# Two attention mixers on one core: the products with the values move ahead of the next step's transposes

## The chip, the cores and the metric

The kernel runs on one core of one Trainium2 chip. The metric is device time in microseconds (us) for one execution of the whole kernel, as the median over runs. The engines are TensorE (PE in the profile, with its weight loads shown apart as PEld), VectorE (DVE), ScalarE (ACT), GpSimd (POOL) and SyncE (SP, which issues most DMAs).

## The reference, cut to what matters

A two-layer encoder over 1024 tokens of width 1024. Each layer has an attention mixer, a layer norm, a mixture of 32 experts and another layer norm. Only the two mixers matter here.

```python
def ab_mixer(x, w_in, w_out, sinks, t5_bias):          # layer 0
    proj = x @ w_in
    qa, ka, va, qb, kb, vb = jnp.split(proj, splits, axis=-1)
    ya = swa_sink_attention(qa, ka, va, sinks, t5_bias)  # softmax over 128 frames, 8 heads
    yb = stick_breaking_attention(qb, kb, vb)            # causal, no softmax, 8 heads
    return jnp.concatenate([ya, yb], axis=-1) @ w_out

def c_mixer(x, w_in, w_out, rel_table):                # layer 1
    q, k, v = jnp.split(x @ w_in, 3, axis=-1)
    y = chunk_band_attention(q, k, v, rel_table)         # softmax over own chunk + 8 before, 16 heads
    return y @ w_out

# in each of them, for a block of queries of one head:
#   scores = q @ k.T ; p = probabilities of the scores ; out = p @ v
```

## The kernel before, in words

**Tiling.** Heads are worked in pairs: the two heads of a pair sit in partitions 0 to 63 and 64 to 127. A step `s` is one block of 128 queries (`t` = 0 to 7) of one pair, so each layer has 8 pairs x 8 = 64 steps. In layer 0 pairs 0 to 3 are of kind "a" (softmax, up to 2 blocks of 128 keys) and pairs 4 to 7 of kind "b" (stick breaking, `t` + 1 blocks). In layer 1 all pairs are of kind "c" (softmax, up to 5 blocks).

**What a step does.** Per step, for each head `h` of the pair:

- TensorE makes the scores (`scores`, L676: 6 or 12 matmuls in float32r on 64 x 128 tiles of the array, profile form `64*128`).
- Softmax: VectorE adds the bias (`lower`, L897), ScalarE takes the exponential (`soft`, L799), VectorE multiplies by the reciprocal sum (`scale`, L914). Stick breaking: ScalarE takes a sigmoid (`sigmoid`, L810), VectorE scans it (`product`, L926). Both give `p_ready`.
- TensorE transposes the probabilities 128 x 128 at a time (`turn`, L688, form `128*128`): the "low" turn takes up to four key blocks, the "high" turn those above four, through the same PSUM bank of that head. After each turn the bank is copied to SBUF (`keep_turned`, L751): low turns by ScalarE, high turns by VectorE in softmax steps and by ScalarE in stick-breaking steps; the copy gives `t_copied`.
- TensorE multiplies with the values (`apply`, L710: two instructions for each matmul, four per key block, form `128*64`). Four steps share one PSUM bank, which VectorE copies out after every fourth step (`keep_y`, L935 or L940).

**Projections.** Queries, keys and values of the next pair are projected in between, in pieces of 12 matmuls (`project`, L657, form `128*128`, 512 columns). Each step has a list of pieces in two places: `plan.pieces[s][0]` in front of the low turns, `plan.pieces[s][1]` between low and high turns. Pairs 0 and 1 of layer 0 have one piece in front of the low turns in every step, pairs 2 and 3 in every second step (even `t`); pairs 4 to 6 of layer 0 and 0 to 6 of layer 1 have one in front in every step and a second one behind the low turns from `t` = 4 on; the last pair of each layer has none. That makes 102 steps with s > 0 that have a piece in front of the low turns: 15 + 8 + 24 in layer 0 and 55 in layer 1. In the first step of a pair that brings values of its own, the values are transposed too (`turn_values`, L697, copied at L791).

**Order.** Nothing reorders the instructions: each engine runs its own hand-written list, and semaphores tie the lists together. TensorE's list per step is: scores of step s + 1, pieces in front, low turns of s, (turns of the values), pieces behind, high turns of s, products of s - 1.

**Waits of the products.** `apply(s)` waits until all turns of step s are copied (`t_copied` of both heads), and in every fourth step (`t` = 0 or 4) until VectorE has copied out the PSUM bank (`y_kept`). The low turn of s waits for the probabilities (`p_ready`) and for the copy of the previous turn of its head; the high turn waits for the copy of the low turn. `scores(s + 1)` waits until the scores of s have been read (`s_read`). VectorE's list per step is: `lower` or `product` of s + 1, parts of projections (L360, L860, L871), `scale` of s + 1, copies of high turns, more parts of projections, and in every fourth step `keep_y(s - 1)`. ScalarE's list per step is: exponential or sigmoid of s + 1, parts of projections, copies of low turns, copies of the values, high turns (stick breaking only), more parts.

Of the kernel before, what the change touches and what calls it, by code (L numbers as in the profile page):

```python
# [194 lines left out]
def build(nc, x, ab_w_in, ab_w_out, ab_sinks, t5_bias, c_w_in, c_w_out, c_rel_bias, ln_gain, ln_bias,  # L195
          moe_w_group, moe_b_group, moe_w_router, moe_b_router, moe_w_gate, moe_w_up, moe_w_down, out):
    ctx = ExitStack()
    with ctx:
# [22 lines left out]
        def bank(b, n=1):  # L221
            return psum[:, b * BANK:(b + n) * BANK]
# [286 lines left out]
        def attention(layer, lead):  # L509
# [14 lines left out]
            def w_slot(i):  # L524
                return i if i < plan.first else i % 2
# [51 lines left out]
            def need(eng, sem, n):  # L577

                if n > 0:
                    eng.wait_ge(sem, n)  # L580
# [23 lines left out]
            def high(pair, t):  # L604
                return pair.blocks[t] > 4

            def job_bank(i, g):
                return bank(6 + plan.nth[i, g] % 2 if i < plan.first else B_PROJ)

            def half_cols(g):  # L610
                return slice(g * BANK, (g + 1) * BANK)
# [30 lines left out]
            def _(pe):  # L642
                def project(i, g, part):

                    steps = ((w_hi[w_slot(i)], x_hi), (w_hi[w_slot(i)], x_lo), (w_lo[w_slot(i)], x_hi))
                    for a in range(12 * part, 12 * part + 12):
                        k, c = a // CH, a % CH
                        if a == 0:
                            n = plan.nth[i, g]
                            need(pe, proj_kept, n - (1 if n <= 2 * plan.first else 0))  # L650
                            need(pe, hi_ready, i + 1 - lead.early)
                            if i == 0 and g == 0:
                                lead.half_ready(pe)
                        if k == 2 and c == 0:
                            need(pe, lo_ready, i + 1 - lead.early)
                        w, xs = steps[k]
                        mm = pe.matmul(job_bank(i, g), w[:, c * P:(c + 1) * P], xs[:, c, half_cols(g)],  # L657
                                       start=(a == 0), stop=(a == 23))
                    if part == 1:
                        mm.then_inc(proj_done, 1)  # L660

                def scores(s):
                    pair, t = plan.at(s)
                    if t == 0:
                        pe.wait_ge(proj_kept, plan.needed(pair.n))
                    for h in range(2):
                        need(pe, s_read[h], s)
                    b, kv, k0 = pair.n % 2, pair.kv, pair.key0(t)
                    places = [score_pieces(pair, t, h) for h in range(2)]
                    done = [None, None]  # L670
                    for a, w in places[0][1]:
                        for k, (qs, ks) in enumerate(((q_hi, k_hi), (q_lo, k_hi), (q_hi, k_lo))):
                            for h in range(2):
                                own = slice(DH * h, DH * (h + 1))
                                at = places[h][0] + a
                                done[h] = pe.matmul(psum[:, at:at + w], qs[b][own, t * P:(t + 1) * P],  # L676
                                                    ks[kv][own, k0 + a:k0 + a + w], start=(k == 0), stop=(k == 2))
                    for h in range(2):
                        done[h].then_inc(s_ready[h], 1)

                def turn(s, h, what):
                    pair, t = plan.at(s)
                    g = 0 if what == "low" else 1
                    if what == "low":
                        pe.wait_ge(p_ready[h], s + 1)
                    need(pe, t_copied[h], plan.group[s][what])
                    for b in range(4 * g, min(pair.blocks[t], 4 * g + 4)):
                        mm = pe.transpose(bank(B_TURN + h)[:, (b - 4 * g) * P:(b - 4 * g + 1) * P],  # L688
                                          probs_of(s, h)[:, b * P:(b + 1) * P], ident[:])
                    mm.then_inc(t_ready[h], 1)  # L690

                def turn_values(s, h):
                    pair, _ = plan.at(s)
                    pe.wait_ge(proj_kept, 2 * plan.index[V, pair.n] + 2)
                    need(pe, t_copied[h], plan.group[s]["values"])
                    for j in range(4):
                        mm = pe.transpose(bank(B_TURN + h)[:, j * P:(j + 1) * P],  # L697
                                          v_t[:, (4 * h + j) * P:(4 * h + j + 1) * P], ident[:])
                    mm.then_inc(t_ready[h], 1)

                def apply(s):
                    pair, t = plan.at(s)
                    if t % 4 == 0:
                        need(pe, y_kept, s // 4)
                    for h in range(2):
                        pe.wait_ge(t_copied[h], plan.groups_to(s))
                    kt = pair.key0(t) // P
                    for b in range(pair.blocks[t]):
                        for h in range(2):
                            mm = pe.matmul(bank(B_OUT)[DH * h:DH * (h + 1), (t % 4) * P:(t % 4 + 1) * P],  # L710
                                           v_r[pair.kv][:, (kt + b) * P + DH * h:(kt + b) * P + DH * (h + 1)],
                                           probs_t[s % 2][h][:, b * P:(b + 1) * P],
                                           start=(b == 0), stop=(b == pair.blocks[t] - 1))
                    mm.then_inc(o_ready, 1)
# [6 lines left out]
                for s in range(plan.steps):  # L721
                    pair, t = plan.at(s)
                    if s == 0:
                        for piece in plan.pieces[s][0]:
                            project(*piece)
                    if s + 1 < plan.steps:
                        scores(s + 1)
                    if s > 0:
                        for piece in plan.pieces[s][0]:
                            project(*piece)  # L730
                    for h in range(2):
                        turn(s, h, "low")
                    if "values" in plan.group[s]:
                        for h in range(2):
                            turn_values(s, h)
                    for piece in plan.pieces[s][1]:
                        project(*piece)
                    if high(pair, t):
                        for h in range(2):
                            turn(s, h, "high")  # L740
                    if s > 0:
                        apply(s - 1)
                apply(plan.steps - 1)

            def keep_turned(eng, copy, s, h, what):
# [1770 lines left out]
```

## Time and profile before

| | |
|---|---|
| median of 3 runs | 2438.29 us (2435.85 to 2438.32) |
| profiled execution, its own time | 2434.3 us |
| span of the profiled execution, first to last instruction | 2432.0 us |
| granted TensorE clock, mean | 0.982 |
| busy share of the span, page part 1 | PE 95%, PEld 78%, DVE 74%, ACT 56%, POOL 11% |
| steps of layer 0's mixer | 53.4 to 403.3 us of the span |
| steps of layer 1's mixer | 1216.7 to 1660.3 us of the span |

Times of the trace count from the first instruction. A row of the timeline has start, length, engine, line, operation, output and inputs, forms, count of merged instructions, and in brackets the engine's idle time before the first of them with the one that ended it. Engine rows of matmuls overlap: each matmul's modelled length reaches over the start of the next, so distances are read from start to start.

### The profile page before, as it was taken

What the parts mean: (1) busy time and instruction counts of PE and PEld (TensorE: products, weight loads), DVE (VectorE), ACT (ScalarE), POOL (GpSimd) and SP (SyncE); (2) the same over time, 40 slices, a digit from 0 to 9 for tenths busy, and PEclk for the clock granted to TensorE, in tenths of its full rate; (3) what the DMA queues carried; (4) which work ended last, traced back from release to release, by engine and by line L of the source; (5) the groups of instructions that cost most, each with busy time, mean ns of one, the idle gap of its engine ahead of it and who ended that gap; (6) DMA issues with size and microseconds to landing.
All of it is one profiled execution on the core that took longest, in us unless ns stands there. A gap on an engine that the chain in (4) does not pass through costs nothing. (4 is left out here: it accounts for less than half of the span.)

```text
span 2432.0 us, 34076 instructions
## 1 busy us (share of the span) xinstructions
PE 2318.8 (95%) x12892; PEld 1892.7 (78%) x12892; DVE 1787.7 (74%) x2512; ACT 1369.7 (56%) x1670; POOL 272.3 (11%) x243
## 2 busy tenths in 40 slices
PE   8999998989999999998899999998979999999996
PEld 6767886877888888886677777776868888888883
DVE  4565557568999999997555455556579999999997
ACT  3454446026777777775344444444037777777774
POOL 0000000001212111111400000000012112211104
PEclk9999999989999999999999999999989999999999
DMA  4110004228999999998211111105049999999986
GB/s 127 27 31 27 27 10 124 113 96 346 390 387 376 387 383 385 388 389 321 93 45 44 40 38 38 38 36 176 35 173 392 395 396 398 391 378 381 373 340 256
DMA packets 155501, 534.36 MB, mean 220 GB/s; under 512 B 39584, under 2 KB 79544, under 8 KB 106184
## 3 DMA queue, kind: packets, MB, share of 16 engines
q1 hardware_dynamic: 136208, 498.45, 54.2%
q0 software_dynamic: 18496, 33.60, 3.6%
q8 instruction: 106, 1.74, 0.3%
q14 instruction: 59, 0.48, 0.1%
q10 hardware_dynamic: 632, 0.10, 0.0%
HBM read 515.21 MB, written 50.41 MB: 233 GB/s over the span
## 5 line engine op out<-in xcount | busy, mean ns | idle before, releaser
L360 DVE TENSOR_TENSOR arena<-arena,arena 128x2048 fp32r<-128x2048 f32 (+1 forms) x458 | 957.0, 2119 | 65.6 <-ACT arena L1937 50.3
L1937 ACT CAST arena<-arena 128x2048 fp32r<-128x2048 f32 x384 | 716.5, 1918 | 131.4 <-PE psum L1656 115.5
L1656 PE MATMUL psum<-arena,arena 128*128 128x512 f32 x3072 | 732.3, 394 | 0.1
L1656 PEld LDWEIGHTS psum<-arena,arena 128*128 128x128 f32 x3072 | 568.5, 188 | 114.1 <-issue 0.4
L657 PE MATMUL psum<-arena,arena 128*128 128x512 f32 x2016 | 505.5, 401 | 6.3 <-DVE arena L360 5.6
L657 PEld LDWEIGHTS psum<-arena,arena 128*128 128x128 f32 x2016 | 369.1, 189 | 100.2 <-issue 11.4
L1667 PE MATMUL psum<-arena,arena 128*128 128x512 f32 x1536 | 359.9, 390 | 2.8 <-DVE arena L360 2.8
L1667 PEld LDWEIGHTS psum<-arena,arena 128*128 128x128 f32 x1536 | 287.9, 188 | 64.5 <-DVE arena L360 4.6
L360 DVE TENSOR_TENSOR arena<-psum,arena 128x512 fp32r<-128x512 f32 (+1 forms) x186 | 160.6, 871 | 110.6 <-ACT arena L782 55.3
L799 ACT ACTIVATE arena<-arena,arena 128x640 f32<-128x640 f32 (+4 forms) x192 | 120.0, 626 | 204.9 <-DVE arena L897 154.5
L1188 PE MATMUL psum<-arena,arena 128*128 128x512 f32 x768 | 190.6, 404 | 9.5 <-ACT arena L356 6.9
L751 ACT COPY arena<-psum 128x512 f32<-128x512 f32 (+3 forms) x288 | 119.7, 467 | 115.2 <-PE psum L688 114.6
L351 PEld LDWEIGHTS psum<-ident,arena 128*128 128x128 f32 x1024 | 143.6, 195 | 45.8 <-issue 19.4
L1188 PEld LDWEIGHTS psum<-arena,arena 128*128 128x128 f32 x768 | 146.1, 194 | 40.9 <-issue 7.3
L351 PE MATMUL psum<-ident,arena 128*128 128x128 f32 x1024 | 148.4, 285 | 28.9 <-DMA arena<-x_rows,slot_rows 12.8
L1754 POOL DMA_INDIRECT arena<-x_rows,slot_rows x64 | 118.3, 1848 | 500.7 <-DMA expert_rows<-arena,slot_rows 456.5
L688 PE MATMUL psum<-ident,arena 128*128 128x128 f32 x888 | 130.3, 276 | 16.2 <-ACT arena L751 11.0
L688 PEld LDWEIGHTS psum<-ident,arena 128*128 128x128 f32 x888 | 105.0, 140 | 44.7 <-ACT arena L751 14.7
L897 DVE CUSTOM_DVE_ANT_0 arena<-psum,arena 128x640 f32<-128x640 f32 (+3 forms) x192 | 104.9, 572 | 30.8 <-PE psum L676 30.5
L710 PE MATMUL psum<-arena,arena 128*64 128x128 f32 x1776 | 126.8, 283 | 0.0
L676 PE MATMUL psum<-arena,arena 64*128 64x320 f32 (+5 forms) x1056 | 114.9, 337 | 2.5 <-DVE arena L897 1.3
L1759 POOL DMA_INDIRECT expert_rows<-arena,slot_rows x64 | 63.9, 998 | 469.9 <-DVE arena L2084 462.7
(179 smaller groups left out, 1667.3 us busy)
## 6 DMA issues: line engine op xcount, KB each, us to landing
arena<-in_moe_w_gate SPq DMA_DIRECT2D x128, 1024.0 KB, 9.1
arena<-in_moe_w_up SPq DMA_DIRECT2D x128, 1024.0 KB, 7.9
arena<-in_moe_w_down SPq DMA_DIRECT2D x128, 1024.0 KB, 7.1
arena<-expert_rows SPq DMA_DIRECT2D x32, 512.0 KB, 10.8
x_rows<-arena SPq DMA_DIRECT2D x24, 512.0 KB, 2.6
arena<-in_c_w_in SPq DMA_DIRECT2D x24, 512.0 KB, 9.6
arena<-x_rows SPq DMA_DIRECT2D x24, 512.0 KB, 8.2
arena<-in_x SPq DMA_DIRECT2D x16, 512.0 KB, 6.7
```

Source lines behind the costliest of these rows:

```text
L351: m = pe.transpose(dst_bank[:, j * P:(j + 1) * P], rows[:, c0 + j:rows.shape[1]:stride], ident[:])
L360: return eng.tensor_tensor(tile, src, high.bitcast(F32), ALU.subtract)
L657: mm = pe.matmul(job_bank(i, g), w[:, c * P:(c + 1) * P], xs[:, c, half_cols(g)], start=(a == 0), stop=(a == 23))
L688: mm = pe.transpose(bank(B_TURN + h)[:, (b - 4 * g) * P:(b - 4 * g + 1) * P], probs_of(s, h)[:, b * P:(b + 1) * P], ident[:])
L710: mm = pe.matmul(bank(B_OUT)[DH * h:DH * (h + 1), (t % 4) * P:(t % 4 + 1) * P], v_r[pair.kv][:, (kt + b) * P + DH * h:(kt + b) * P + DH * ...
L751: copy(probs_t[s % 2][h][:, a:b], bank(B_TURN + h)[:, 0:b - a]).then_inc(t_copied[h], 1)
L799: act.activation(probs_a[s % 2][h][:, 0:ahead + nk], biased[h][:, 0:ahead + nk], ACT.Exp, bias=low[s % 2][h], scale=-1.0, accum_out=rowsum ...
L1188: return pe.matmul(bank(2 * (t % 2) + half), ys[:, c, t * P:(t + 1) * P], w[:, c, half * BANK:(half + 1) * BANK], start=(k == 0 and c == 0 ...
L1656: mm = pe.matmul(bank(o), cs[:, c * P:(c + 1) * P], ws[:, c * FF:(c + 1) * FF], start=(k == 0 and c == 0), stop=(k == 2 and c == CH - 1))
L1667: mm = pe.matmul(bank(B_Y + s), hs[:, c * P:(c + 1) * P], ws[:, c * D + s * BANK:c * D + (s + 1) * BANK], start=(k == 0 and c == 0), stop= ...
L1754: pool.indirect_dma_start(out=rows[b], out_offset=None, in_=x1_dram, in_offset=bass.IndirectOffsetOnAxis(ap=token, axis=0), bounds_check=S ...
L1937: act.copy(w_hi[w][:, cols], self.raw[w][:, cols]).then_inc(hi_ready[w], 1)
```

## The change

The call of `apply(s - 1)`, the products of the step before with the values, moves within TensorE's list: from the end of the step, behind the high turns, to a place behind the pieces in front and ahead of the low turns. The new list per step is: scores of s + 1, pieces in front, products of s - 1, low turns of s, (turns of the values), pieces behind, high turns of s. `apply` itself, its waits, the lists of the other engines and all buffers stay as they are.

```diff
                     if s > 0:
                         for piece in plan.pieces[s][0]:
                             project(*piece)
+                    if s > 0:
+                        apply(s - 1)
                     for h in range(2):
                         turn(s, h, "low")
                     if "values" in plan.group[s]:
@@
                     if high(pair, t):
                         for h in range(2):
                             turn(s, h, "high")
-                    if s > 0:
-                        apply(s - 1)
                 apply(plan.steps - 1)
```

## Rows read from the trace of the kernel before

**Rows 1.** Windows: stretch, length, busy time of PE, PEld, DVE, ACT, POOL, clock, DMA.
```profile
132.20:184.00 51.80, 46.29 (x349) 34.21 (x348) 35.83 (x156) 31.23 (x99) 0.00 (x0) 1.00 0.07 20
367.80:403.30 35.50, 30.89 (x324) 23.32 (x322) 22.27 (x22) 20.18 (x40) 0.00 (x0) 1.00 0.23 51
1216.70:1620.20 403.50, 399.67 (x2815) 321.03 (x2815) 206.52 (x588) 175.76 (x402) 3.49 (x24) 1.00 0.12 36
1620.20:1660.30 40.10, 29.31 (x276) 22.26 (x274) 21.13 (x66) 18.39 (x46) 0.00 (x0) 0.91 0.14 51
```

**Rows 2.** Waits of PE, 1228 to 1618: who waited for whom, total us, times, longest.
```profile
PE psum L697 <- ACT arena L751: 2.0, 6, 0.3
```

**Rows 3.** Timeline of PE, layer 1, steps 25 to 27 (pair 3).
```profile
1402.71 3.02 PE L657 MATMUL psum<-arena,arena 128*128 128x512 f32 x12
1405.57 0.82 PE L688 MATMUL psum<-ident,arena 128*128 128x128 f32 x6
1406.32 0.66 PE L710 MATMUL psum<-arena,arena 128*64 128x128 f32 x8
1406.90 1.15 PE L676 MATMUL psum<-arena,arena 64*128 64x320 f32 x12
...
1410.83 1.03 PE L688 MATMUL psum<-ident,arena 128*128 128x128 f32 x8
1411.80 0.88 PE L710 MATMUL psum<-arena,arena 128*64 128x128 f32 x12
```

**Rows 4.** Timeline of PE, first step of layer 0.
```profile
53.88 3.02 PE L657 MATMUL psum<-arena,arena 128*128 128x512 f32 x12
56.83 0.62 PE L676 MATMUL psum<-arena,arena 64*128 64x256 f32 x6
...
60.18 1.06 PE L697 MATMUL psum<-ident,arena 128*128 128x128 f32 x8 [2.36 <-ACT arena L751]
61.17 0.62 PE L676 MATMUL psum<-arena,arena 64*128 64x256 f32 x6
```

**Rows 5.** Timeline of PEld: a load behind a piece, one behind turns.
```profile
1405.34 0.81 PEld L688 LDWEIGHTS psum<-ident,arena 128*128 128x128 f32 x6
1406.31 0.42 PEld L710 LDWEIGHTS psum<-arena,arena 128*64 128x64 f32 x8 [0.17 <-issue]
```

**Rows 6.** Timeline of PEld, first step of layer 0: a load behind a piece, new form.
```profile
56.83 0.42 PEld L676 LDWEIGHTS psum<-arena,arena 64*128 64x128 f32 x6 [0.35 <-issue]
```

**Rows 7.** Timeline, last pair of layer 1 (steps 56 to 63).
```profile
1620.85 0.42 DVE L897 CUSTOM_DVE_ANT_0 arena<-psum,arena 128x256 f32<-128x256 f32 x1 [0.81 <-PE psum L676]
...
1622.70 1.06 PE L697 MATMUL psum<-ident,arena 128*128 128x128 f32 x8 [1.52 <-ACT arena L751]
...
1639.58 1.98 PE L710 MATMUL psum<-arena,arena 128*64 128x128 f32 x16
1641.48 1.68 PE L676 MATMUL psum<-arena,arena 64*128 64x320 f32 x12
...
1646.32 0.96 PE L688 MATMUL psum<-ident,arena 128*128 128x128 f32 x2 [2.13 <-ACT arena L751]
...
1647.21 2.40 PE L710 MATMUL psum<-arena,arena 128*64 128x128 f32 x20
1649.54 1.15 PE L676 MATMUL psum<-arena,arena 64*128 64x320 f32 x12
...
1654.58 1.31 PE L710 MATMUL psum<-arena,arena 128*64 128x128 f32 x20
1655.82 1.09 PE L688 MATMUL psum<-ident,arena 128*128 128x128 f32 x8
```

**Rows 8.** Waits of PE, 367.8 to 403.3 (last pair of layer 0).
```profile
PE psum L688 <- ACT arena L751: 3.8, 4, 1.5
```

**Rows 9.** Timeline, last pair of layer 0: the copy of the output bank.
```profile
385.04 1.10 DVE L940 TENSOR_SCALAR arena<-psum,arena 128x128 f32<-128x128 f32 x4
```

**Rows 10.** Waits of PE, 132.2 to 184 (pairs 2 and 3 of layer 0).
```profile
PE psum L688 <- DVE arena L914: 3.6, 4, 1.4
```

## The prediction

> **What bounds the kernel now.** The change touches TensorE's list in the two mixers alone, so I read those first by windows [rows 1]. While a next pair is being projected, TensorE never rests: it is busy for 399.7 of 403.5 us over the first seven pairs of layer 1. VectorE and ScalarE are at about half. The last pair of each layer has no pieces and is another regime: 29.3 of 40.1 us and 30.9 of 35.5 us. Pairs 2 and 3 of layer 0, where every second step has no piece, lie between (46.3 of 51.8 us). Busy includes pipeline overlap, so I then asked for the waits: from 1228 to 1618 us TensorE waits 2.0 us in all, always for the turned values, which the change leaves as it is [rows 2]. In the steps with pieces there is thus no wait that the moved products could fill. There the question is only what TensorE's own list costs in the new order. In the last pairs the question is which waits the products can fall into.
>
> **Same work, other neighbours.** The change adds and removes no instruction. `apply` issues matmuls only; no DMA and nothing of SP's or POOL's lists moves. What alters inside the list is who stands beside whom. The form of the array changes between kinds of work: pieces and turns `128*128`, products `128*64`, scores `64*128`. Neighbours before: scores, piece, turns, products, scores, which is three changes of form. After: scores, piece, products, turns, scores, which is four.
>
> Read start to start:
> - Piece to turns, same form: 12 matmuls of a piece at 1402.71, turns at 1405.57, so 2.86 us [rows 3].
> - Piece to another form: 12 matmuls at 53.88, scores at 56.83, so 2.95 us [rows 4]. The trace has no piece followed by products; this is the nearest row, and in both the last matmul has 512 columns. The difference is 0.09 us.
> - Turns to products: 8 turns take 0.97 us to the next start [rows 3]; 8 turns of values to scores take 0.99 [rows 4]. So turns to scores, the new end of a step, costs the same within 0.02.
> - Products to scores: 8 take 0.58 us [rows 3]; products to turns: 20 take 1.24 [rows 7], which is 0.055 for each more and the same 0.20 at the border.
>
> So of four borders one alone is dearer: piece to products in place of piece to turns. The loads show why: the turns' load starts at 1405.34 with no idle time before it, while the products' load sits idle 0.17 us and starts with its matmul [rows 5], and behind a piece 0.35 us [rows 6]. The steps with a piece in front and s > 0 are 102. 102 x 0.09 = **+9.2 us**. Bounds: 0 if the load is prefetched after all, and 16 if the array waits out the modelled end of a matmul.
>
> The same 0.09 can be weighed against a rule. The Trainium skill ("TensorEngine Tiling (Array Packing)", Key Properties) says that a change of tiling mode drains TensorE, while another tile of the same mode doesn't. Taken strictly, to the modelled end of the piece's last matmul, the new border would cost 0.07 us more (the 12 matmuls are busy for 3.02 us [rows 4]), and the sum above would be about 16 us; by the rows the next work starts 2.95 us behind the first, ahead of that end, and I keep 9.2.
>
> **New waits in steps with pieces: none, and what covers them.** `apply(s - 1)` now waits ahead of the low turns for the copies of step s - 1, formerly covered by the products of s - 2 as well. What is left as cover is the scores and a piece, over 3.3 us, against copies of about 1.1 us and the bank's copy of 0.7 to 1.1 us. Turns of s come later by the products (0.3 to 1.8 us), and so do their copies; ScalarE and VectorE have half their time free [rows 1]. Bounds: 0 and 0.1 us a step.
>
> **Steps without a piece in pairs 2 and 3 of layer 0** (eight). The low turns wait for `scale` 3.6 us in all [rows 10]; the products can now go into this. But the next scores then wait for `lower`, which VectorE starts behind that same `scale`, so nearly none comes out (about -0.1 in two steps, 0 in three). In the others the copies of low turns made later, with no piece as cover, stop the products for some 0.2 us. I take +0.5 us; bounds -3.6 and +2.4.
>
> **Last pair of layer 1.** Here the loop runs scores, bias, exponential, copy of the low turns (ScalarE copies only behind the exponentials of the next step), high turns, products, next scores. The high turns wait 2.13 us for that copy, and products come behind them, ahead of the next scores [rows 7]. After the change the products fall into the wait and the next scores follow the high turns at once. What comes off the loop is the time of the products as the trace had it:
> - ahead of scores(62): 1639.58 to 1641.48, 1.9 us
> - ahead of scores(63): 1647.21 to 1649.54, 2.3 us; partly at the lower clock level of 1.2 GHz (mean granted 0.91 in the stretch, [rows 1]), for 20 products take 1.24 at 2.4 GHz
> - at the first step, the products of step 55 (1.24 us) fall into the wait of 1.52 us ahead of the turned values, but the high turns of 55 and the copies behind them come 1.24 later; VectorE had 0.81 us of idle time before its first `lower`, so 0.43 is given back: 0.8 us
> - at the end, the products of step 61 are hidden too, yet those of 62 and 63 now each wait for their copies: 0.3 us left.
>
> In steps 57 to 60 VectorE and ScalarE set the pace, and nothing is won. Sum **-5.3 us**; bounds 0 and -7 (with the low clock gone as well).
>
> **Last pair of layer 0.** High turns wait 3.8 us in four waits [rows 8]. The products ahead of scores(62) take 1.0 us and are hidden. Those of step 60 would be too, but they now wait for the bank to be copied out, which ends at 386.14, 1.1 us behind the scores [rows 9], and the tail waits for copies as in layer 1. **-1.0 us**; bounds +1 and -3.
>
> **Sum.** 9.2 + 0.5 - 5.3 - 1.0 = +3.4 us. This is reckoned in an execution of 2434.3 us (span 2432.0 and 2.3 around it), 4.0 us under the median; I add it to the median: 2438.29 + 3.4 = **2441.7 us**. What lies behind each mixer starts at the block's end and moves with it.
>
> **Rivals.**
> - *The load is prefetched across the change of form, or the border is free.* The last-pair gains stay alone: -5.8 us, 2432.5. For it: turns behind a piece have their load ahead. Against it: a load behind a change of form is idle 0.17 or 0.35 us in every row [rows 5, 6]. 0.09. By the Trainium skill ("TensorE: Matmul & The Clock Gate", Part 2) a load can be pulled ahead of matmuls in flight; the rows show this only where the form stays.
> - *The last pairs give nothing back.* Place: steps 59 to 62. The products wait there for the low turns' copies, which ScalarE makes behind its exponentials; the low turns stand behind them. If copy, products and low turn together outlast the 2.13 us until the next copy is due, the high turns come as much later as the next scores come earlier. The price is the 6.3 us of both pairs: +9.7, 2448.0. It decides as soon as the products start over 0.5 us behind the scores. 0.14.
> - *The border waits for the modelled end.* +10.2 us, 2448.5, against the rows above. 0.05.
> - *Later copies hold up the scores.* The later high turns push VectorE's copies, bias and `s_read` until scores wait, in the 40 steps that have pieces and high turns, 0.1 us each: +7.4, 2445.7. Speaks against it: the half-idle engines. 0.08.
>
> **How the numbers follow.** A measurement of this kernel can tell about 0.2%, 4.9 us, from no change. The forecast case has 0.64: 0.56 within that and 0.08 above it. Of the first rival 0.08 is faster and 0.01 within; the second and third are slower, 0.19; of the fourth 0.05 is slower and 0.03 within. Faster 0.08, same 0.60, slower 0.32. The range leaves out the first rival and the third (0.14 together) and some of what lies beyond the second and the bounds; it goes from 2435 to 2448.
>
> **What would show it.** Right: in the steps with pieces, no waits but those for the turned values, and the piece-to-products distance at 2.95 us for 12 matmuls; seven pairs of layer 1 longer by about 55 x 0.09 = 5.0 us, and its last pair down from 40.1 to about 35. Wrong: the distance at 2.86, a wait of PE L710 for L751 or L935 in steps with pieces, or high turns in the last pairs that still wait some 2 us while the products wait too.

## The result, and the profile after

The changed kernel takes 2460.25 us (2458.76 to 2464.19, four runs) against 2438.31 us in the runs of the kernel before beside it: 21.9 us more, ratio 1.0092, 95% interval 1.0076 to 1.0108. The forecast was 2441.7 with a range from 2435 to 2448. The sign of the sum was right, its size was not.

Windows of the changed kernel, cut at the same steps as [rows 1], with pairs 0 and 1 of layer 0 in the first one too (columns as there):

```profile
53.00:188.76 135.76, 129.51 (x847) 93.84 (x847) 85.15 (x360) 70.54 (x213) 2.98 (x14) 0.97 0.12 30
188.76:377.49 188.73, 184.89 (x1298) 143.64 (x1297) 93.30 (x110) 75.03 (x146) 0.00 (x0) 1.00 0.07 21
377.49:412.15 34.66, 30.53 (x323) 23.41 (x322) 22.94 (x23) 21.38 (x42) 0.00 (x0) 1.00 0.28 62
1225.84:1648.52 422.68, 409.87 (x2815) 317.09 (x2815) 203.80 (x586) 177.31 (x402) 3.49 (x24) 1.00 0.12 35
1648.52:1682.70 34.18, 26.77 (x275) 20.18 (x274) 21.78 (x69) 18.40 (x46) 0.00 (x0) 1.00 0.17 63
```

The first seven pairs of layer 1 take 422.7 us in place of 403.5 [rows 1], and its last pair 34.2 in place of 40.1. In layer 0 the mixer goes from 349.9 to 359.2 us. Both mixers together are 22.5 us longer, which is about the whole loss between the medians. The spans of the two profiled executions differ by more, 30.3 us (2432.0 and 2462.3). The rest lies behind the second mixer, in code that the change leaves as it is: that part takes 771.7 us in the trace before and 779.6 after, and 771.3 to 776.8 in the traces of the runs below, whatever the order of the products.

In the seven pairs TensorE now waits for something that [rows 2] did not have. Waits of PE in the changed kernel, 1225.84 to 1648.5, then 188.8 to 377.4 (pairs 4 to 6 of layer 0):

```profile
PE psum L657 <- DVE arena L871: 7.4, 13, 0.7
PE psum L697 <- ACT arena L751: 3.8, 7, 1.7
...
PE psum L657 <- DVE arena L885: 1.3, 3, 0.4
PE psum L657 <- DVE arena L860: 1.2, 6, 0.2
```

The pieces of the projection (L657) wait for VectorE's copies out of the projection's PSUM bank (L871, L860, L885). It isn't the products that wait, and not the turns. (The wait for the turned values, L697, is no new one: from 1216.7 to 1620.2 us the kernel before has 3.8 us of it too; [rows 2] leave out its first pair.) The timeline shows where. First the kernel before, at the border from step 22 to step 23, then the changed kernel at the same place:

```profile
1380.87 0.38 PE L688 MATMUL psum<-ident,arena 128*128 128x128 f32 x2
...
1381.18 0.49 DVE L751 COPY arena<-psum 128x128 f32<-128x128 f32 x2 [2.67 <-PE psum L688]
1381.18 1.31 PE L710 MATMUL psum<-arena,arena 128*64 128x128 f32 x20
1381.58 0.68 DVE L871 COPY arena<-psum 128x512 f32<-128x512 f32 x1
...
1382.42 0.55 PE L676 MATMUL psum<-arena,arena 64*128 64x128 f32 x6
...
1382.90 0.50 PE L657 MATMUL psum<-arena,arena 128*128 128x512 f32 x1
```
```profile
1398.34 0.38 PE L688 MATMUL psum<-ident,arena 128*128 128x128 f32 x2
1398.65 0.49 DVE L751 COPY arena<-psum 128x128 f32<-128x128 f32 x2 [3.00 <-PE psum L688]
...
1398.65 0.55 PE L676 MATMUL psum<-arena,arena 64*128 64x128 f32 x6
...
1399.06 0.68 DVE L871 COPY arena<-psum 128x512 f32<-128x512 f32 x1
...
1399.79 2.99 PE L657 MATMUL psum<-arena,arena 128*128 128x512 f32 x12 [0.59 <-DVE arena L871]
```

The piece behind the low turns and the piece in front of the next step share one PSUM bank. Between them stood the high turns, the products and the scores; now the high turns and the scores alone. VectorE empties the bank behind its copies of the high turns, at 1382.26 before, which was 0.64 us ahead of the next piece. Take away the 1.24 us of the 20 products (1381.18 to 1382.42) and the next piece comes 0.60 us too early. The row shows 0.59 of idle time, counted from the modelled end of the scores; from the start of the scores to the start of the piece it is 1.14 us in place of 0.48, so 0.66 more.

This last distance measures the waits for the bank in every step, those too short for the list above included. In layer 1 it is longer by 0.19 us at `t` = 5 and 6, by 0.66 at `t` = 7 and by 0.59 at `t` = 0 (0.82 in pair 2), and by nothing in the other steps: 11.1 us in all. In pairs 4 to 6 of layer 0 it adds up to 3.6 us. Together these are 14.7 us.

The borders, in steps 26 and 27 of the changed kernel (timeline of PE):

```profile
1424.14 0.88 PE L688 MATMUL psum<-ident,arena 128*128 128x128 f32 x6
1424.95 1.15 PE L676 MATMUL psum<-arena,arena 64*128 64x320 f32 x12
1426.02 3.02 PE L657 MATMUL psum<-arena,arena 128*128 128x512 f32 x12
1428.97 0.88 PE L710 MATMUL psum<-arena,arena 128*64 128x128 f32 x12
1429.78 1.09 PE L688 MATMUL psum<-ident,arena 128*128 128x128 f32 x8
1430.80 1.15 PE L676 MATMUL psum<-arena,arena 64*128 64x320 f32 x12
```

A piece of 12 to the products takes 2.95 us from start to start, exactly the forecast. But 6 and 8 low turns, now behind products, take 0.81 and 1.02 us to the next start, where they took 0.75 (1405.57 to 1406.32) and 0.97 [rows 3]. Between the first two transposes behind another form lie 0.165 us in place of 0.109. Over all 102 new borders the products start 0.318 us (median) behind the start of the last matmul of the piece, where turns start 0.230 to 0.232 behind it. So a step pays 0.087 + 0.058 = 0.145 us.

The last pair of layer 1 around scores(62) and scores(63), to be held against [rows 7] (timeline of PE, changed kernel):

```profile
1666.62 0.33 PE L688 MATMUL psum<-ident,arena 128*128 128x128 f32 x1 [0.16 <-ACT arena L751]
1666.88 1.14 PE L676 MATMUL psum<-arena,arena 64*128 64x320 f32 x12
1667.95 1.31 PE L710 MATMUL psum<-arena,arena 128*64 128x128 f32 x20
1669.20 1.09 PE L688 MATMUL psum<-ident,arena 128*128 128x128 f32 x8
1671.18 0.33 PE L688 MATMUL psum<-ident,arena 128*128 128x128 f32 x1 [0.90 <-ACT arena L751]
1671.67 0.33 PE L688 MATMUL psum<-ident,arena 128*128 128x128 f32 x1 [0.16 <-ACT arena L751]
1671.93 1.16 PE L676 MATMUL psum<-arena,arena 64*128 64x320 f32 x12
```

From scores(62) to scores(63) it is 5.05 us in place of 8.06; the products fill a wait that was 2.13 us and is now 0.90. Of the 3.01 us, 2.33 are the products that stood between the high turns and scores(63) in [rows 7]; another 0.54 is the row of the scores before them, 1.68 us long there, partly at 1.2 GHz, and 1.14 here.

### The profile page after: what moved, and what is told of

It is laid out like the page before. It is cut to its first block and busy times, and to the rows that moved or that the text cites. A ratio compares the mean times of both kernels' runs of the same rounds, so it can differ in the third digit from the quotient of the medians.

```text
span 2462.3 us, 34076 instructions
## 1 busy us (share of the span) xinstructions
PE 2339.5 (95%) x12892; PEld 1886.1 (77%) x12892; DVE 1784.6 (72%) x2512; ACT 1372.3 (56%) x1670; POOL 266.2 (11%) x243
## 5 line engine op out<-in xcount | busy, mean ns | idle before, releaser
L657 PE MATMUL psum<-arena,arena 128*128 128x512 f32 x2016 | 505.1, 401 | 18.2 <-DVE arena L871 7.4
L657 PEld LDWEIGHTS psum<-arena,arena 128*128 128x128 f32 x2016 | 369.2, 189 | 114.5 <-DVE arena L360 10.1
L351 PEld LDWEIGHTS psum<-ident,arena 128*128 128x128 f32 x1024 | 142.6, 195 | 49.7 <-issue 21.9
L1754 POOL DMA_INDIRECT arena<-x_rows,slot_rows x64 | 111.9, 1749 | 494.5 <-DMA expert_rows<-arena,slot_rows 449.8
L710 PEld LDWEIGHTS psum<-arena,arena 128*64 128x64 f32 x1776 | 94.8, 136 | 48.4 <-issue 39.7
L688 PEld LDWEIGHTS psum<-ident,arena 128*128 128x128 f32 x888 | 97.4, 140 | 36.6 <-issue 19.7
```

The source lines that it names most:

```text
L351: m = pe.transpose(dst_bank[:, j * P:(j + 1) * P], rows[:, c0 + j:rows.shape[1]:stride], ident[:])
L1754: pool.indirect_dma_start(out=rows[b], out_offset=None, in_=x1_dram, in_offset=bass.IndirectOffsetOnAxis(ap=token, axis=0), bounds_check=S ...
```

## The experiments

Each run places the call of `apply(s - 1)` by a condition, or alters the order on VectorE and ScalarE. The loss can be followed step by step, from the start of the scores of s + 1 to those of s + 2. Here are the differences to the kernel before for pair 5 of layer 1 (steps 40 to 47), whose lengths before are 6.40, 4.47, 5.08, 5.70, 8.92, 9.11, 9.11 and 8.53 us. Pairs 1 to 6 agree within 0.05, pair 2 at t = 0 excepted (0.2 more, beside the copy of the output bank):

| us, t = | 0 | 1 | 2 | 3 | 4 | 5 | 6 | 7 |
|---|---|---|---|---|---|---|---|---|
| the change | +0.74 | +0.15 | +0.15 | +0.16 | +0.13 | +0.33 | +0.37 | +0.83 |
| early_no_piece | 0.00 | 0.00 | 0.00 | 0.00 | 0.00 | 0.00 | 0.00 | 0.00 |
| early_with_piece | +0.70 | +0.15 | +0.15 | +0.16 | +0.12 | +0.37 | +0.37 | +0.78 |
| pieces_kept_first | +0.20 | +0.15 | +0.15 | +0.16 | +0.12 | +0.33 | +0.33 | +0.31 |
| products_behind_scores | +0.05 | +0.18 | +0.05 | 0.00 | +0.78 | +0.79 | +0.01 | +0.15 |
| border_alone | 0.00 | +0.15 | +0.15 | +0.16 | -0.06 | 0.00 | 0.00 | 0.00 |
| early_piece_behind | +0.55 | 0.00 | 0.00 | 0.00 | +0.15 | +0.33 | +0.37 | +0.81 |

### The two halves of the change

`early_no_piece` moves the products only where no piece stands in front, `early_with_piece` only where one does.

```diff
+                    if s > 0 and (not plan.pieces[s][0]):     # early_with_piece: (plan.pieces[s][0])
+                        apply(s - 1)
                     for h in range(2):
                         turn(s, h, "low")
...
-                    if s > 0:
+                    if s > 0 and not (not plan.pieces[s][0]): # early_with_piece: not (plan.pieces[s][0])
                         apply(s - 1)
```

> The products of s - 1 stand ahead of the low turns only in the steps that have no piece in front (8 in layer 0's pairs 2 and 3, 8 in the last pair of each layer); in the other 102 steps they stay at the end of the step. Theory (the loss sits in the steps with a piece in front, the gain in the last pairs): faster than before, by the 5.9 us that the trace of the changed kernel shows for the last pair of layer 1 and 1 us for that of layer 0, about -7 us, 2431. Rival (the products ahead of the low turns cost in every step, by waiting for the copies): at or above 2438.

Measured: 2430.85 us, ratio 0.9969 (0.9958 to 0.9980), 7.3 us faster than before. No step with a piece changed by 0.01 us or more in the pair above, and the last pairs took 34.3 and 33.9 us (35.5 and 40.1 in [rows 1]). The windows of this run, last pair of layer 0, seven pairs of layer 1, its last pair:

```profile
367.60:401.92 34.32, 30.45 (x324) 23.38 (x322) 22.26 (x22) 20.71 (x40) 0.00 (x0) 1.00 0.23 53
1213.98:1617.36 403.38, 399.66 (x2815) 321.19 (x2814) 206.45 (x588) 175.61 (x402) 3.49 (x24) 1.00 0.13 36
1617.36:1651.27 33.91, 26.73 (x276) 20.20 (x274) 20.81 (x66) 18.45 (x46) 0.00 (x0) 1.00 0.16 62
```

> The complement: the products stand ahead of the low turns only in the 102 steps that have a piece in front. Theory: all of the loss and none of the gain, 22 + 7 = +29 us, 2467; of it 102 x 0.145 = 14.8 us are borders between forms of the array and some 15 us are waits of the pieces in front for their PSUM bank. Rival (the loss is spread over all steps): about +16 us or less.

Measured: 2468.43 us, ratio 1.0128 (1.0114 to 1.0143), 30.3 us slower. The halves make -7.3 and +30.3, together +23.0; the whole change made +21.9. The loss sits in the steps with a piece in front, the gain in those without. Nearly all of the gain is in the last pairs.

### The border alone, and the steps with a piece behind

`border_alone` moves the products in the 50 steps that have a piece in front, none behind and t > 0; `early_piece_behind` in the 40 steps that have both.

```diff
+                    if s > 0 and (plan.pieces[s][0] and not plan.pieces[s][1] and t > 0):
+                        apply(s - 1)          # early_piece_behind: (plan.pieces[s][0] and plan.pieces[s][1])
...
-                    if s > 0:
+                    if s > 0 and not (plan.pieces[s][0] and not plan.pieces[s][1] and t > 0):
                         apply(s - 1)
```

> The products stand ahead of the low turns only in the 50 steps with t > 0 that have a piece in front and none behind (20 in pairs 0 to 3 and 9 in pairs 4 to 6 of layer 0, 21 in layer 1), so that no piece in front follows a piece behind under the new order. Theory: only the border is paid, 50 x 0.145 = +7.3 us, 0.30%, of which 0.087 a step lies between the piece and the products and 0.058 inside the first low turns behind the products; no new wait of PE L657. Rival (the border is worth 0.09, as forecast, and the rest comes from waits): +4.5 us. Rival (the first low turns cost nothing, since the loop absorbs them): +4.5 us or less as well.

Measured: 2443.16 against 2436.97 us beside it, 6.2 us slower, ratio 1.0022 (1.0011 to 1.0033), which is 2.7 to 8.0 us. That holds +7.3 and +4.5 alike, so the time doesn't tell them apart. The trace does: +0.15, +0.15 and +0.16 us a step, not 0.09, and in the seven pairs no wait of L657 is left. Waits of PE, 1218.2 to 1621:

```profile
PE psum L697 <- ACT arena L753: 4.1, 7, 2.1
```

The following step with the products still at its end (t = 4) is 0.06 shorter in all these pairs; its pieces are a little quicker inside. I have no cause for that.

> The products stand ahead of the low turns only in the 40 steps that have a piece behind the low turns as well (t = 4 to 7 of pairs 4 to 6 in layer 0 and of pairs 0 to 6 in layer 1). There the products no longer stand between the piece behind and the piece in front of the next step, which share one PSUM bank. Theory: 40 borders of 0.145 us are 5.8 us, and all waits for the bank come back, which the run with the 50 other steps did not have; the trace of the changed kernel has some 1.7 us a pair for them in layer 1 and 1.2 in layer 0, about 15 us. Together +21 us, 0.85%. Rival (each moved product costs about the same wherever it stands): 40 / 50 of the border run, +4 to +6 us.

Measured: 2460.63 us against 2439.20 beside it, ratio 1.0088 (1.0067 to 1.0109), 21.4 us slower with fewer steps moved than the run before. All waits for the bank are back. Waits of PE, 1220.8 to 1639.6 (L873 is L871 here, two lines having been added):

```profile
PE psum L657 <- DVE arena L873: 7.4, 13, 0.7
```

By the medians a step with moved products costs 0.12 us where no piece stands behind and 0.54 where one does. The step at t = 0, where the products are not moved, still loses 0.55: it pays for the cover that was taken away in step 7 of the pair before. The two runs together make +27.6 us; with the border of the 12 steps at t = 0 that neither of them moves (12 x 0.145 = 1.7) that is 29.3, against the 30.3 of `early_with_piece`.

### Who is late at the bank

```diff
                     # VectorE; the same on ScalarE for stick-breaking steps; on top of the change
-                    if high(pair, t) and pair.soft:
-                        for h in range(2):
-                            keep_turned(dve, dve.tensor_copy, s, h, "high")
                     for i, g in plan.halves_ended(s, 1):
                         keep_half(i, g)
+                    if high(pair, t) and pair.soft:
+                        for h in range(2):
+                            keep_turned(dve, dve.tensor_copy, s, h, "high")
```

> The changed kernel, but VectorE (and ScalarE in stick-breaking steps) takes the piece behind the low turns out of its PSUM bank before it copies the high turns, no longer after. Theory (the pieces in front wait for VectorE, which stands behind 0.49 us of copies of high turns that now come later): the waits of PE L657 for L871 (7.4 us) and L860 (2.8 us) go nearly altogether in layer 1, those for L885 in layer 0 stay (their chain has no copy of turns in it): about -9 us against the changed kernel, 2451. The borders stay at 102 x 0.145. Rival (the bank is late since its last matmul is late, whatever VectorE does first): no change, 2460.

Measured: 2452.06 us, ratio 1.0056 (1.0042 to 1.0070), 8.2 us under the changed kernel. At t = 7 and 0 the loss falls from 0.83 and 0.74 to 0.31 and 0.20, as the copy at L871 starts at once behind the last matmul of the piece (all engines, border from step 23 to step 24):

```profile
1401.56 0.39 PE L688 MATMUL psum<-ident,arena 128*128 128x128 f32 x2
1401.76 0.69 DVE L871 COPY arena<-psum 128x512 f32<-128x512 f32 x1 [5.92 <-PE psum L657]
...
1401.87 0.63 PE L676 MATMUL psum<-arena,arena 64*128 64x256 f32 x6
...
1402.50 1.20 PE L657 MATMUL psum<-arena,arena 128*128 128x512 f32 x4
```

At t = 5 and 6 of layer 1 nothing is won, against what I expected. There the piece makes queries: ScalarE writes its part first (L780, 0.60 us), VectorE the other behind it (L860, 0.69), and that chain alone is longer than high turns and scores. In the changed kernel (all engines, border from step 29 to step 30), where the copies of the high turns stand ahead of L860 and still don't hold it up:

```profile
1448.97 0.38 PE L688 MATMUL psum<-ident,arena 128*128 128x128 f32 x2
1449.17 0.60 ACT L780 ACTIVATE arena<-psum 128x512 fp32r<-128x512 f32 x1 [2.12 <-PE psum L657]
...
1449.81 0.69 DVE L860 SCALAR_TENSOR_TENSOR arena<-psum,arena 128x512 fp32r<-128x512 f32 x1
...
1450.55 0.49 PE L657 MATMUL psum<-arena,arena 128*128 128x512 f32 x1
```

In layer 0 the high turns of these pairs are copied by ScalarE, ahead of L780, and there the new order does win at t = 5 and 6: the loss falls from 0.41 and 0.40 to 0.12 and 0.21 in pair 5. So of the lost cover one part was spent by copies of turns standing ahead in VectorE's list (in ScalarE's in layer 0's pairs 4 to 6), and one part by the bank's own copies.

The control is the same reordering on the kernel before.

> Control for the run in which pieces are kept first: the kernel before, with VectorE and ScalarE taking the piece behind the low turns out of its bank ahead of the copies of the high turns. Theory (in the old order the products cover the copy of the bank): no difference that can be measured, within 1 us. Rival (keeping the pieces first is a gain of its own, and took 8 us off the changed kernel for that reason): about -8 us.

Measured: 2438.24 against 2436.97 us beside it, ratio 1.0003 (0.9991 to 1.0014). The order on VectorE and ScalarE is worth nothing that can be measured as long as the products cover it.

### Products behind the scores

```diff
                     if s > 0:
+                        apply(s - 1)
                         for piece in plan.pieces[s][0]:
                             project(*piece)
...
-                    if s > 0:
-                        apply(s - 1)
```

> The products of s - 1 stand directly behind the scores of s + 1, ahead of the piece in front: scores, products, piece, turns, so three changes of form per step again, and the products are back as cover between a piece behind the low turns and the piece in front of the next step. Theory: neither the border (0.145 a step) nor the wait of pieces for their bank is left. What can be new are waits of the products for the copies of the turned values (13 times 0.5 us) and for the copy of the output bank (10 times 1 us), against -6 us in the last pairs: 2438 to 2450. Rival (the loss comes from the products standing ahead of the low turns, whatever is beside them): 2460 or more.

Measured: 2471.63 us, ratio 1.0140 (1.0125 to 1.0155), 33.5 us slower: the time is the rival's, and my range missed it by over 20 us. Yet the two costs did go: at t = 3 and 6 the table has 0.00 and +0.01, with the products ahead of the low turns and three changes of form, and L657 no longer waits for its bank. In their place the products wait. Waits of PE, 53 to 428, then 1239.4 to 1692.9:

```profile
PE psum L710 <- ACT arena L751: 16.2, 29, 1.3
PE psum L710 <- DVE arena L940: 4.6, 4, 1.3
...
PE psum L710 <- ACT arena L751: 7.0, 10, 0.8
PE psum L710 <- DVE arena L935: 5.0, 7, 0.7
```

(The changed kernel has 2.3, 0.8, 1.8 and 0 us in these four rows; the 1.8 are in the last pair.) I had counted on the turned values and the output bank only. In layer 0 the low turns' copies stand on ScalarE behind a copy and a split of the projection, and the scores cover hardly any of it (all engines, step 12):

```profile
115.98 0.60 ACT L780 ACTIVATE arena<-psum 128x512 fp32r<-128x512 f32 x1 [1.82 <-PE psum L657]
...
116.31 0.62 PE L676 MATMUL psum<-arena,arena 64*128 64x256 f32 x6
116.47 1.04 ACT L770 CAST arena<-arena 128x1024 fp32r<-128x1024 f32 x1
...
117.41 0.65 ACT L751 COPY arena<-psum 128x256 f32<-128x256 f32 x2
...
118.21 0.66 PE L710 MATMUL psum<-arena,arena 128*64 128x128 f32 x8 [1.28 <-ACT arena L751]
```

### The last pairs alone

```diff
+                    if s > 0 and (s >= plan.steps - TILES):
+                        apply(s - 1)
...
-                    if s > 0:
+                    if s > 0 and not (s >= plan.steps - TILES):
                         apply(s - 1)
```

> The products stand ahead of the low turns only in the eight steps of the last pair of each layer, not in the eight steps without a piece in pairs 2 and 3 of layer 0. Theory: the whole gain is made in the last pairs, so this is as fast as the kernel with both, -7 us, 2431. Rival (half of the gain is made in pairs 2 and 3, where the turns waited 3.6 us for the scaling): -3.5 us.

Measured: 2436.04 against 2439.20 us beside it, ratio 0.9984 (0.9970 to 0.9998). So the time alone doesn't decide between -7 and the rival's -3.5: the interval, -7.3 to -0.5 us, holds both. The traces speak against the rival. The stretch from scores(17) to scores(34) of layer 0 holds pairs 2 and 3. `early_piece_behind` has the old order in it and `early_no_piece` the new one, both at full clock (the granted clock is the third column from the right), and they differ by 0.29 us; `early_last_pairs` has the old order too, but a granted clock of 0.95. In this order:

```profile
129.26:190.82 61.56, 55.71 (x411) 41.49 (x409) 41.21 (x172) 34.95 (x110) 0.09 (x1) 1.00 0.09 27
130.33:191.60 61.27, 55.65 (x410) 41.51 (x408) 41.20 (x172) 34.99 (x110) 0.00 (x0) 1.00 0.09 27
128.99:193.39 64.40, 58.66 (x410) 43.66 (x409) 41.29 (x172) 34.93 (x110) 0.00 (x0) 0.95 0.09 26
```

The last pair of layer 0 gains 1.16 us in both runs. In the last pair of layer 1 every step agrees within 0.01 us but the end, which is 2.24 us longer in `early_last_pairs`; TensorE's clock was at its lower level, 1.2 GHz, in part of it:

```profile
1644.00:1657.40 13.40, 10.91 (x93) 8.33 (x93) 4.69 (x15) 3.91 (x9) 0.00 (x0) 0.76 0.00 0
```

So pairs 2 and 3 add some 0.3 us in the traces, too little for the times to show. `early_no_piece` has the largest gain of the versions tried, though its interval meets that of `early_last_pairs`.

## Why the prediction was wrong, point by point

- **What bounds the steps with pieces**: right. TensorE had no wait there, and `early_no_piece` leaves these steps at 403.4 us.
- **The border** was mis-sized, +9.2 forecast, 102 x 0.145 = 14.8 measured. The distance from piece to products was right (2.95 us), and so was the next start behind products and behind turns. The step that failed was "so of four borders one alone is dearer": it priced products to turns by the start of the first turn only, and took the turns themselves to last as long as before. The 0.058 us lie behind the first turn, and were to be seen in rows on record: 8 turns behind another form are busy for 1.09 us at 1655.82 [rows 7], those behind a piece for 1.03 at 1410.83 [rows 3]. The Trainium skill ("TensorEngine Tiling (Array Packing)", Key Properties) names the drain at such a change; the trace agrees in so far as the next work starts later, but 0.07 us ahead of the modelled end of the piece: that border costs 0.087 us, where the strict reading had 0.16.
- **"New waits in steps with pieces: none"** is the step that made the forecast wrong: it put at nothing what measured 15 us. I listed what `apply` waits for and what waits for the turns, and not what stood on the far side of the place the products left. With them went the cover of the projection's bank. Step by step, what is left above the border is 11.2 us in layer 1 and 3.7 in layer 0, 15 us in all, and the distances from scores to piece show 14.7 of it directly. The upper bound of 0.1 us a step is exceeded at t = 5, 6, 7 and 0. The fourth rival had the right place in time, the later high turns, but the wrong victim: scores and `s_read`, which did not wait in these steps, in place of the piece in front.
- **Half-idle engines as an argument** failed with it. VectorE is busy half of the time [rows 1], but at the moment that counts it has copies of turns, then the bank, 1.1 us in a row.
- **Steps without a piece in pairs 2 and 3**: +0.5 forecast; in the changed kernel these eight steps are 1.2 us shorter in sum, within the bounds given. Only a part of it comes from moving the products in them: in `early_with_piece`, which doesn't, they are already 0.7 us shorter, and in `early_no_piece`, which moves nothing else there, they gain 0.25.
- **Last pair of layer 1**: -5.3 forecast, 40.1 to 34.2 us, -5.9. By steps it is 0.9 at the first step (0.8 forecast), 2.0 and 3.0 ahead of scores(62) and scores(63) (1.9 and 2.3 forecast) and nothing at the end (0.3 forecast). The filled wait held. The part that is clock is less sure, as the stretches at 1.2 GHz move from trace to trace: the pair takes 40.1 to 43.9 us in the five traces with the old order there and 33.9 to 36.1 in the five with the new one. **Last pair of layer 0**: -1.0 forecast, -0.8 measured; the products did wait 0.84 us for the copy of the output bank, as forecast.
- **Rivals**: a free border is excluded by `border_alone`, one that waits for the modelled end of the piece by the 2.95 us above, last pairs that give nothing back by `early_no_piece`.

The new sum is 14.8 + 15 - 1.2 - 5.9 - 0.8 = +22 us.

## What to carry to other kernels

Before moving work within the list of an engine that is the bound, ask two things: what waits where it arrives, and what it covered where it leaves. For the second, go through every buffer that is written ahead of the old place and written again behind it, and take the slack from a row: here 0.64 us of slack against 1.24 us of products would have given a delay of 0.60 us ahead of the runs. Where no wait is to be filled, as in the steps with a piece here, a move had nothing to win; keep it to the steps that do wait, as `early_no_piece` did.

## What the runs showed of the hardware

- A change of the array's form showed two costs here: behind a matmul with 512 columns the next one starts 0.318 us later in place of 0.230 to 0.232 within the form (+0.087), and between the first and second transposes behind such a change lie 0.165 us in place of 0.109.
- Stretches at the lower clock land in other places from run to run and move a single trace by 1 to 3 us (the end of layer 1's mixer by 2.24 us above; with the same order, pairs 2 and 3 of layer 0 take 61.56 us at a granted clock of 1.00 and 64.40 at 0.95). Differences of single steps in the pairs in the middle of layer 1 hold to about 0.01 us where the clock is full, while medians of whole executions leave some 3 us of 2438 open.
